# Layer 1's sample rows moved from a stage of their own into the loop over the prompt pairs

**Profiler page.** One profiled execution on the slowest core, in us unless ns is written; L12 is line 12 of the kernel. 1 busy time (PEld: TensorE's weight loads), 2 busy tenths in 40 slices (PEclk: granted clock), 3 DMA queues, 4 the chain that ended last, 5 costly groups with the idle time before them and its releaser, 6 DMA issues.

```text
span 2242.8 us, 43003 instructions
## 1 busy us (share of the span) xinstructions
PE 2129.7 (95%) x17499; PEld 2019.0 (90%) x17499; DVE 1016.1 (45%) x1448; ACT 703.8 (31%) x875; POOL 336.0 (15%) x301
## 2 busy tenths in 40 slices
PE   6999999989869999999999999999997899999997
PEld 6999999969635899999999999999985669999997
DVE  7433334567894543333363333345524244333334
ACT  5322223331235333222343322234124233322232
POOL 2110011134222111001111100112502011100111
PEclk9999999999979999999999999999998999999998
DMA  6324423322553232432333234232333212222222
GB/s 228 112 91 140 160 86 109 101 62 66 194 168 95 76 120 91 141 127 94 106 122 134 89 108 150 94 119 90 107 119 146 95 57 94 89 85 101 85 75 73
DMA packets 60066, 246.56 MB, mean 110 GB/s; under 512 B 8642, under 2 KB 30538, under 8 KB 42930
## 3 DMA queue, kind: packets, MB, share of 16 engines
q1 hardware_dynamic: 58082, 212.31, 28.3%
q10 hardware_dynamic: 1872, 32.67, 4.0%
HBM read 234.67 MB, written 34.80 MB: 120 GB/s over the span
## 4 chain that ended last, share of the span: by engine, by line
PE 86%; DVE 8%; ACT 2%; issue 2%; SPq 1%; DMA 0%; ACTq 0%; POOL 0%; DVEq 0%; POOLq 0%
PE ps L568 78%; PE ps L778 1%; DVE tkw L1812 1%; DVE wl L1406 1%; PE ps L797 1%; DVE tk L1809 1%; PE ps L757 1%; DVE xl L1419 1%; PE ps L1020 1%; ACT wh L1104 1%; PE ps L765 1%; ACT pbuf L1243 1%; DVE a_sc L1881 1%; SPq L412 0%; DVE pbuf L1632 0%
## 5 line engine op out<-in xcount | busy, mean ns | idle before, releaser
L568 PE MATMUL ps<-xh,wh 128*128 128x260 f32 x3296 | 667.0, 283 | 5.7 <-DVE memv L1459 3.3
L568 PE MATMUL ps<-xh,wl 128*128 128x260 f32 x3296 | 665.6, 284 | 0.0
L568 PE MATMUL ps<-xl,wh 128*128 128x260 f32 x3296 | 664.5, 283 | 0.0
L1406 DVE TENSOR_TENSOR wl<-raw,wh 128x2048 fp32r<-128x2048 f32 x181 | 421.4, 2329 | 330.2 <-ACT wh L1104 330.2
L568 PEld LDWEIGHTS ps<-xh,wh 128*128 128x128 f32 x3296 | 510.3, 189 | 6.6 <-DVE memv L1459 3.6
L568 PEld LDWEIGHTS ps<-xh,wl 128*128 128x128 f32 x3296 | 509.6, 189 | 0.0
L568 PEld LDWEIGHTS ps<-xl,wh 128*128 128x128 f32 x3296 | 508.2, 189 | 0.0
L1104 ACT ACTIVATE wh<-raw 128x2048 fp32r<-128x2048 f32 x181 | 344.8, 1906 | 350.9 <-PE ps L568 288.4
L568 PE MATMUL ps<-acth,wh 128*128 128x260 f32 x1600 | 323.2, 283 | 8.5 <-DVE actl L1920 4.5
L568 PE MATMUL ps<-actl,wh 128*128 128x260 f32 x1600 | 323.6, 284 | 0.0
L568 PE MATMUL ps<-acth,wl 128*128 128x260 f32 x1600 | 322.5, 283 | 0.0
(11 more groups left out here) (268 smaller groups left out, 1662.1 us busy)
## 6 DMA issues: line engine op xcount, KB each, us to landing
raw<-in_w_ffn_in SPq DMA_DIRECT2D x88, 1024.0 KB, 4.9
raw<-in_w_ffn_out SPq DMA_DIRECT2D x32, 768.0 KB, 4.3
raw<-in_w_ffn_out SPq DMA_DIRECT2D x32, 640.0 KB, 3.9
raw<-in_w_in_b SPq DMA_DIRECT2D x10, 1024.0 KB, 5.0
raw<-in_w_in_a SPq DMA_DIRECT2D x9, 1024.0 KB, 4.9
out_state<-in_state ACTq DMA_DIRECT2D x8, 1022.0 KB, 5.8
ring_w<-in_kpool SPq DMA_DIRECT2D x48, 128.0 KB, 2.3
raw<-in_w_mem SPq DMA_DIRECT2D x4, 1024.0 KB, 6.9
```

The lines of the kernel that those rows point to most:

```text
L568: mm = pe.matmul(o, w(kt), moving, start=(kt == 0 and i == 0), stop=(kt == nk - 1 and i == 2))
L1406: dve.tensor_tensor(wl[:, n % 2, :], raw[:, n % 2, :], wh[:, n % 2, :].bitcast(F32), ALU.subtract)\
```

**Timings so far.**

| What | Value |
|---|---|
| time, median of 3 runs | 2246.3 us (2244.7 to 2247.81) |
| the profiled execution's own time | 2244.77 us |
| its span in the trace | 2242.8 us |
| busy share of the span: TensorE, VectorE, ScalarE, GpSimd | 95%, 45%, 31%, 15% |
| granted TensorE clock, mean of the execution | 0.975 of full speed |
| stretch 1680.0 to 1699.0 us (8 memory pairs of layer 1) | TensorE busy 17.97 us, clock 0.83 |
| stretch 1699.0 to 1769.5 us (8 wide pairs) | TensorE busy 52.85 us, clock 0.88 |
| stretch 1769.5 to 1815.8 us (sample rows) | TensorE busy 42.42 us, clock 1.00 |

**Task.**

```python
def mixer_b_sample(p, bufs):
    q, kv, mq = prep_b(p, PAST_LEN + jnp.arange(t))          # 8 samples, 1 token each
    for g, (w, d) in enumerate(((128, 1), (512, 4), (2048, 16))):
        cat = jnp.concatenate([bufs[g], kv[:, :, g]], axis=1)
        loc = dilated_offsets(bufs[g].shape[1], t, w, d)     # 128, 128, 64 old keys and the new one
        stats.append(dilated_stats(q[:, :, g], cat[:, np.maximum(loc, 0)], loc >= 0))
    o = combine_groups(stats)                                # one softmax over the three groups, 4 heads
...
os_, mqs, bs = mixer_b_sample(hs @ w_in_b[j], [bf[j] for bf in bufs_in])
ys = ys + jnp.concatenate([os_, mem_attention(mqs, cache_mem_kv[i])], axis=-1) @ w_out
```

**Patch.** Layer 1's sample rows get the form of layer 0's: scores, turns and value products are called from the pair loop at fixed pairs, four samples in four bands of PSUM, and `sample_rows` with its helpers on all engines goes. The memory pairs of layer 1 now use one score buffer instead of two in turn, as the second one's banks hold the rows' scores. The order of the ring's loads, the slots and the place of the weight splits of the output product change with it. The output buffer is split in two after all its columns are there, not first the prompt's and then the samples'.

```diff
-                one = u < len(pairs[0]) and q["cols"] <= 256
+                one = q["cols"] <= 256
...
+        ROWS_AT_B = {0: "first_b", 2: "turn_mem_b", 3: "keys_b", 6: "turn_b"}
+        FIRST_B = pairs[1][8]["u"]
+        VALUES_AFTER.update({FIRST_B + 1: ("mem_b", 0), FIRST_B + 2: ("mem_b", 1), FIRST_B + 4: ("b", 0), FIRST_B + 6: ("b", 1)})
...
 # loads
+            ring_loads("mem", "key", 1)
             for i in range(10):
                 load(plan["in_b"] + i, ins["w_in_b"][i])
...
+            values_moved(1)
             for r in range(2):
                 sp.dma_start(b_mask[r], ins["mask_b"][r]).then_inc(bmask_loaded[r], 16)
-            ring_loads("mem", "key", 1)
             ring_loads("b", "key", 1)
+            values_moved(2)
+            ring_loads("mem", "value", 1)
+            ring_loads("b", "value", 1)
...
 # TensorE
+                if q["u"] == FIRST_B:
+                    pe.wait_ge(rows_copied, 5)
...
+                    if n == 0 and us[0]["u"] == pairs[1][0]["u"] and k in ROWS_AT_B:
+                        rows_step_b(ROWS_AT_B[k])
...
+            def rows_step_b(what):
+                scored, turned = psf[:, 1024:1536], psf[:, 1536:2048]
+                if what == "first_b":
+                    pe.wait_ge(q_placed, Q_PLACED["b"])
+                    for n in range(2):
+                        for p in range(2):
+                            for kg in range(3):
+                                for g in range(4):
+                                    at = ((2 * kg + p) * NSAMP + 4 * n + g) * 32
+                                    pe.matmul(psf[32 * g:32 * g + 32, 1344 + NSAMP * kg:1352 + NSAMP * kg], qblk[:, at:at + 32],
+                                              b_tiles[6 + 2 * kg + p][:, SEQ:T], start=(n == 0 and p == 0), stop=(p == 1),
+                                              skip_group_check=True)
+                    mem_scores(1)
+                elif what == "keys_b":
+                    its = items_of("b", "key", 1)
+                    for n in range(2):
+                        for it in its[2 * n:2 * n + 2]:
+                            pe.wait_ge(r_loaded[it["slot"]], it["loaded"])
+                        for p in range(2):
+                            k_at = 0
+                            for kg, w in enumerate(KEYS_B):
+                                for g in range(4):
+                                    it, b = its[2 * n + g // 2], 4 * n + g
+                                    at, o = ((2 * kg + p) * NSAMP + b) * 32, (b - it["first"]) * 640 + 2 * k_at + p * w
+                                    mm = pe.matmul(psf[32 * g:32 * g + 32, 1024 + k_at:1024 + k_at + w], qblk[:, at:at + 32],
+                                                   slot(it["slot"])[:, o:o + w], start=(n == 0 and p == 0), stop=(p == 1),
+                                                   skip_group_check=True)
...
             attend(1, pairs[1][8:])
-            sample_rows()
+            rows_finish()
             tiles_out(B)
...
 # ScalarE
                     if us[0]["u"] == 0:
                         rows_step(k)
+                    elif us[0]["u"] == pairs[1][0]["u"]:
+                        rows_step_b(k)
+                    elif k == 6:
+                        weight_head(1, 0)
...
             attend(pairs[1][8:])
-            sample_rows()
+            outputs_head(B)
+            weight_head(1, 1)
             tiles_out(B)
...
 # VectorE
+            rows_masks_b()
+            place_rows(B, ("mem_b", "b"))
+            attend(pairs[1][:8], None, rows_step_b)
+            attend(pairs[1][8:], None, weight_rest)
+            rows_store_b()
+            outputs_rest(B)
+            split(B["out_chunk"] + 1)
             tiles_out(B)
```

More of the change, by code:

```diff
@@ L89, in ring_plan @@
             r = len(items)
-            slot = placed_in[r] if layer == 0 else (r - 2) % SLOTS
+            slot = placed_in[r]
             dmas = per * NPAGE if kind in ("idx", "a") else 1
@@ L209, in build @@
         diag = tg[:, :, 0:2 * P].rearrange("p s (h q) -> p s h q", h=2)
[L210 to L214, removed]
+        ot = placed("ot", [P, KT, T], F32, X_AT + KT * T)
+        brow, browt = cosf[:, 0:COLS_B], sinf[:, 0:3 * P].rearrange("p (i r) -> p i r", r=P)
+        brown = rstd[0:NSAMP, 0:3 * P].rearrange("p (i r) -> p i r", r=P)
+        offq = grp[:, 0:3 * NSAMP]
+        mine_b = grp[:, 3 * NSAMP:4 * NSAMP]
         qa = qblk[:, 0:512]
@@ L328, in build @@
         FFN_NORM = [0, 2, 3, 5]
-        ROW_KIND = ["mem", "b"]
         KEPT = 5
@@ L341, in build @@
         SEEK_TILE, SEEK_COL = 7, 300
-        Q_PLACED = {"idx": 16, "mem_a": 20, "a": 32, 0: 36, 1: 48}
+        Q_PLACED = {"idx": 16, "mem_a": 20, "a": 32, "mem_b": 36, "b": 48}
         V_MOVED = 16 * 2 * NBLK * 4
-        Q_ZEROED = {"a": 1, "idx": 2, "mem_a": 3, 1: 4, 0: 5}
+        Q_ZEROED = {"a": 1, "idx": 2, "mem_a": 3, "b": 4, "mem_b": 5}
         def slot(i):
             return ring[:, i, :] if i < 2 else ring_w[:, i - 2, :]
[L350 to L360, removed]
         def tokens(tb, g):
@@ L528, in _, with values_moved @@
                 load(plan["out_b"] + i, ins["w_out_b"][i])
-            for g in (1, 2):
+            def values_moved(g):
                 for blk in range(NBLK):
@@ L838, in rows_step @@
                                           stop=(odd == 1 and p == 1))
[L839 to L847, removed]
+                    mem_scores(0)
                 elif what in ("even", "odd"):
@@ L875, in rows_step, with mem_scores @@
                     pe.transpose(scored[0:NSAMP, 0:P], arow[:, PAST:COLS_A], ident[:, :]).then_inc(rows_turned, 1)
+            def mem_scores(layer):
+                for n, it in enumerate(items_of("mem", "key", layer)):
+                    pe.wait_ge(r_loaded[it["slot"]], it["loaded"])
+                    for p in range(2):
+                        for g in range(4):
+                            q_at, k_at = (p * NSAMP + it["first"] + g) * 32, (2 * g + p) * MEM
+                            mm = pe.matmul(psf[32 * g:32 * g + 32, 1536:1536 + MEM], qmem[:, q_at:q_at + 32],
+                                           slot(it["slot"])[:, k_at:k_at + MEM], start=(n == 0 and p == 0),
+                                           stop=(n == 1 and p == 1))
+                    mm.then_inc(r_used, 1)
@@ new lines, in rows_step_b @@
+            def rows_step_b(what):
[15 more added lines that the diff above has]
+                        for it in its[2 * n:2 * n + 2]:
+                            pe.wait_ge(r_loaded[it["slot"]], it["loaded"])
+                        for p in range(2):
+                            k_at = 0
+                            for kg, w in enumerate(KEYS_B):
+                                for g in range(4):
+                                    it, b = its[2 * n + g // 2], 4 * n + g
[3 more added lines that the diff above has]
+                                                   skip_group_check=True)
+                                    if p == 1 and kg == 2 and g % 2:
+                                        mm.then_inc(r_used, 1)
+                                k_at += w
+                elif what == "turn_mem_b":
+                    pe.wait_ge(rows_exp, 3)
+                    for i in range(2):
+                        mm = pe.transpose(turned[:, i * P:(i + 1) * P], mrow[:, i * P:(i + 1) * P], ident[:, :])
+                    mm.then_inc(rows_turned, 1)
+                else:
+                    pe.wait_ge(rows_exp, 4)
+                    pe.wait_ge(rows_copied, 4)
+                    for i, w in enumerate(KEYS_B):
+                        pe.transpose(scored[0:w, i * P:(i + 1) * P], brow[:, i * P:i * P + w], ident[:, :])
+                    for i in range(3):
+                        at = sum(KEYS_B) + NSAMP * i
+                        mm = pe.transpose(turned[0:NSAMP, i * P:(i + 1) * P], brow[:, at:at + NSAMP], ident[:, :])
+                    mm.then_inc(rows_turned, 1)
@@ L888, in rows_weigh @@
                     mm.then_inc(r_used, 1)
[L889 to L893, removed]
+                    return
+                four = items_of("a", "value", 0)[4 * n:4 * n + 4] if kind == "a" else \
+                    [it for it in items_of("b", "value", 1)[2 * n:2 * n + 2] for _ in range(2)]
+                pe.wait_ge(rows_copied, 3 if kind == "a" else 5)
+                for it in four:
+                    pe.wait_ge(r_loaded[it["slot"]], it["loaded"])
+                news = [(arown, a_vs[:, :])] if kind == "a" else [(brown[:, i, :], b_vs[:, i, :]) for i in range(3)]
+                for i, (weights, values) in enumerate(news):
                     for g in range(4):
-                        pe.matmul(psf[32 * g:32 * g + 32, at:at + 256], arown[:, 32 * g:32 * g + 32], a_vs[:, :], start=True,
+                        pe.matmul(psf[32 * g:32 * g + 32, at:at + 256], weights[:, 32 * g:32 * g + 32], values, start=(i == 0),
```

(247 more changed lines are left out.)

35 lines of the change are left out of this document (13 added, 22 removed).

**Estimate beforehand.** It took layer 1's sample rows, alone on TensorE after the last store, as the path: 46.4 - 5.5 - 10.6 - 8.5 = about 22 us saved. It predicted 2224 us, range 2214 to 2236 us.

**After the run.** New time over old: 0.9925, so faster.

In the first measurement the changed kernel takes 2228.9 us (median of 5 runs, 2222.14 to 2234.98) against 2246.3 us before (5 runs, 2243.59 to 2251.34): ratio 0.9925, 95% interval 0.9903 to 0.9947, or 17.4 us less. The profiled execution took 2222.14 us, with a span of 2220.2 us; that is 22.6 us less than the span of before, 2242.8 us.

A forecast was written before the change was run, and what follows sets the result against it.

The forecast's parts named there:

- The stage of the sample rows goes from the path: After layer 1's last pair is stored: sample rows alone hold TensorE until the output product; 46.4 us leave the path.
- A tail of 5.5 us: Between last store and output product: a tail like layer 0's, about 4.3 us, plus perhaps 1 us, returns; together 5.5 us.
- the 1 us allowed for the second weight split: In the tail: the second weight split, now ahead of the first residual additions, may add 1 us.
- The rows' matmuls in the loop cost 10.6 us: Layer 1's pair loop: memory scores, values 4.5 us, narrow scores 2.6, cache scores about 2, turns about 1.5; together 10.6 us.
- its 2.6 us: In the pair loop: 48 narrow scores of new keys, at 5.3 / 96 us each, cost 2.6 us.
- One score buffer for the memory pairs instead of two costs 5 us: Memory pairs: scores wait for the previous pair's mask; 0.6 us allowed for each of eight pairs, 5 us.
- The first wide pair: Start of the wide loop: the first wide pair waits for the last copy of turned rows, 1.5 us.
- Stores and weight split in the loop, 2 us: Inside the wide loop: the stores and the weight split cost 2 us of waits.
- The sum, 22 us saved: Whole change: 46.4 us removed less 5.5 tail, 10.6 row matmuls and 8.5 waits, about 22 us saved.
- The way to a slower kernel: Layer 1's loop: some 3 us held at each of 16 pairs, 48 against 41 us freed, about 2253 us; slower chance 0.03.

**Why the saving came about, and why it was smaller in the median.**

The prediction was 2224 us, with a range of 2214 to 2236 us; the median measured was 2228.9 us. The main cause is the one that it named: layer 1's sample rows no longer run in one band of 32 partitions but in four beside each other. With the same matmuls at the same places, and only their order turned so that each band comes by itself, the kernel took 2265.53 us, against 2232.0 us for the changed kernel on the same chip and 2248.33 us for the one before. At a clock of 1.00, one band alone needs 2.94 us for one sample's products with new and cached values; four bands in turn need 3.00 us for four samples. Without the bands, the move into the loop would have cost time. A part of that cost is more instructions: the products with the new values took 12 for all samples in the stage of before (1.5 us) and take 48 in the loop. The Trainium skill, "TensorE: Matmul & The Clock Gate", Part 3, says that matmuls whose outputs lie in different groups of 32 PSUM partitions run at the same time, with 2.38 times the speed measured for three at 512 columns. The traces agree that they run at the same time: four bands reach 4 x 2.94 / 3.00 = 3.9 times here, at 256 columns.

Point by point:

- *The stage of the sample rows goes from the path, 46.4 us.* Right but for 1 us: no row work but the turn back and the copies stands between the last store and the output product after the change. From the end of the last store (1770.4 us) to the output product (1815.8 us) the stage took 45.4 us; the 46.4 us were counted from 1769.5 us, while that store was still to come.
- *A tail of 5.5 us comes back between the last store and the output product.* It was 4.2 us in the profiled execution; the 1 us allowed for the second weight split did not show.
- *The rows' matmuls in the loop cost 10.6 us.* This is the term that was mis-sized. They took 17.4 us on the chain, turn back left out: narrow scores 0.9, memory scores 2.2, cache scores 2.6, turns 1.2, memory values 2.0, new and cached values 8.6 us. The mistake is in the counting: the prediction divided a row's time by its count of instructions and multiplied by the number of calls, but the trace has two instructions for each call of these fp32 matmuls (16 memory scores are x32, 48 values x96). So the values and memory scores were put at half. Against that, the narrow scores became cheaper than in one band (0.9 us, not 2.7), which the prediction had not reckoned with; its 2.6 us were about what one band took, by two errors that cancelled: half the instructions, at a busy time that counted overlap. And the last of the value products ran at the lower clock (0.50), 5.6 us instead of 3.0.
- *One score buffer for the memory pairs instead of two costs 5 us.* No such cost shows. Once, before the first transposes, the next pair's scores waited 0.88 us for the mask, but the exponent that those transposes needed ended later still. Where no row work falls between them, successive memory pairs followed each other at 2.03 us after and at 2.02 us before. The stretch of the memory pairs grew by 6.9 us, while the scores and turns put into it take 6.8 us by themselves; but other things cancelled in it. TensorE's idle time there grew from 0.7 to 3.5 us (1.55 us within the memory scores with no wait in the trace, 1.16 us before the turn of the memory rows, which waited for their exponent). Against that, the kernel before had run its first 5.7 us at a clock of 0.50, and the changed kernel ran the whole stretch at 1.00: the pairs' own matmuls took 17.97 us before and, as an estimate, 22.07 - 6.8 = 15.3 us after. One buffer in the kernel before was not tried by itself. The first wide pair was released by a store of VectorE, as before (a wait of 0.7 us in both), not by the last copy of turned rows, for which 1.5 us were allowed.
- *Stores and weight split in the loop, 2 us.* The split held the last pair's exponent by 1.8 us: with it out of the loop the step from the last copy of turned scores to the next transposes took 2.48 us, not 4.28.
- *The sum, 22 us saved.* In the profiled execution it was 22.6 us. That it came so near is luck: the terms that were put too high (buffer, first wide pair, tail) covered the one put too low, and the higher clock in the memory pairs covered the idle time that was not in the sum. The median of the runs gained 17.4 us, as the profiled execution was the fastest of its five. The clock has a part in that: the run at a granted clock of 0.973 took 2222.14 us, the one at 0.967 took 2234.81 us, though two runs at 0.970 lay apart as well (2228.47 and 2234.98 us). In a profile of another execution of the same kernel, at 0.967 and with a span 11.5 us longer, the memory and wide pairs took 116.9 us, not 109.0, nearly all of it in TensorE's busy time; another 4.4 us had been lost before the first pair. What makes one execution get less clock than another stays open; it was not tried.
- *The way to a slower kernel, each of the 16 pairs held by some 3 us.* It did not come: TensorE's idle time grew from 0.7 to 3.5 us over the memory pairs and from 18.4 to 20.4 us over the wide pairs, 0.3 us for each pair.

The prediction charged the rows' matmuls in full, as if the place in the loop could hide nothing. That was so for this place: the value products stood after the pair's own products, ahead of the transposes that the next exponent waits for, so their whole time lengthened the loop. Another place hides most of it. With the same products put where TensorE waits for the exponent, the kernel took 2221.72 us, 10.3 us less, TensorE's idle time in the wide loop fell from 20.3 to 14.6 us, and the wide pairs took 73.6 us, near the 71.4 us of before. In the two profiles the wide loop became 14.9 us shorter: 5.7 us of it are idle time, which goes to the place; 9.2 us are busy time for the same matmuls, at a higher clock (0.93, not 0.81), and whether the place brought that clock is not shown.

**What to carry to other kernels.**

Small matmuls that fill one band of the output partitions should go round the bands in the order of issue; the order was worth 33.5 us here, with the lower clock that came with it. Work that is moved into a loop hides only if it stands where its engine waits: compare the engine's idle time in that stretch before and after. And before a row's mean is multiplied, see how many instructions of the trace one call makes.

**What was not expected of the hardware.**

- With 8 columns each, 96 narrow score instructions took 2.7 us in one band and 0.9 us in four, at a clock of 1.00: a third. At a clock of 0.50 they took 3.8 us with the bands one after the other and 1.4 us in turn.
- After the move into the gap, the mean clock of the wide pairs was 0.93, against 0.81 and 0.88 in two profiles of the changed kernel, though the same matmuls ran; its five runs lay within 6 us (2217.6 to 2223.59), those of the changed kernel within 13 us.
- In the changed kernel's first profile, TensorE stood for 1.55 us within the memory scores, with nothing in the trace that it waited for, while the DMA engines were busy throughout that stretch (share 1.02). In its second profile such a stand of 2.01 us lay within the scores with the cached keys instead. What TensorE stood for is not shown.
